# The second chunk of the up projection as four plain quadrants

**Profiler page.** One profiled execution on the slowest core, in us unless ns is written; L12 is line 12 of the kernel. 1 busy time (PEld: TensorE's weight loads), 2 busy tenths in 40 slices (PEclk: granted clock), 3 DMA queues, 4 the chain that ended last, 5 costly groups with the idle time before them and its releaser, 6 DMA issues.

```text
span 1471.7 us, 29170 instructions; the slowest of 8 cores (1462.4 to 1471.7 us)
## 1 busy us (share of the span) xinstructions
PE 1391.2 (95%) x10835; PEld 948.9 (64%) x10835; DVE 1025.8 (70%) x1680; ACT 531.4 (36%) x980; POOL 97.9 (7%) x149
## 2 busy tenths in 40 slices
PE   5899999999999997899989999999999999999996
PEld 2344444576678666777767777677767776666745
DVE  2167467545554468888887777788777777777877
ACT  3267450588872222222222222222222222222244
POOL 1111120000000000000000000000000000000000
PEclk9999999999999999999999999999999999999998
DMA  9986214304128301344443444444434444434436
GB/s 221 179 194 198 64 33 91 58 2 115 31 82 171 66 15 30 59 79 92 75 87 73 75 75 81 87 87 87 87 69 75 75 84 86 87 62 83 86 63 224
DMA packets 45484, 131.99 MB, mean 90 GB/s; under 512 B 4641, under 2 KB 13858, under 8 KB 45218
## 3 DMA queue, kind: packets, MB, share of 16 engines
q0 software_dynamic: 25200, 90.45, 33.8%
q1 hardware_dynamic: 19858, 38.63, 8.4%
q10 hardware_dynamic: 288, 1.05, 0.4%
HBM read 212.16 MB, written 8.39 MB: 150 GB/s over the span
## 4 chain that ended last, share of the span: by engine, by line
PE 76%; DVE 10%; DMA 6%; issue 4%; ACT 2%; DVEq 0%; POOL 0%; ACTq 0%; SPq 0%; POOLq 0%
PE psum L1002 32%; PE psum L1018 17%; PE psum L630 8%; PE psum L960 5%; PE psum L717 4%; PE psum L697 3%; PE psum L1069 3%; DMA arena<-xT_own 3%; DMA arena<-win 2%; PE psum L886 2%; DVE arena L1729 2%; DMA arena<-rope 1%; DVE arena L1732 1%; PE psum L755 1%; DVE arena L1672 1%
## 5 line engine op out<-in xcount | busy, mean ns | idle before, releaser
L1002 PE MATMUL psum<-arena 128*128 128x258 bf16 x4816 | 571.6, 275 | 15.6 <-DVE arena L1773 11.6
L1002 PEld LDWEIGHTS psum<-arena 128*128 128x128 bf16 x4816 | 471.4, 98 | 124.5 <-issue 21.6
L1018 PE MATMUL psum<-arena 128*128 128x512 bf16 x1152 | 276.0, 380 | 13.0 <-DVE arena L1739 10.8
L1323 ACT ACTIVATE arena<-arena 128x512 f32<-128x512 f32 x129 | 104.9, 813 | 460.3 <-DVE arena L1781 228.1
L630 PE MATMUL psum<-arena 128*128 128x512 bf16 (+1 forms) x864 | 192.5, 379 | 1.7 <-DMA arena<-win 1.7
L1018 PEld LDWEIGHTS psum<-arena 128*128 128x128 bf16 x1152 | 112.2, 98 | 118.5 <-issue 16.2
L630 PEld LDWEIGHTS psum<-arena 128*128 128x128 bf16 (+1 forms) x864 | 81.8, 97 | 95.3 <-issue 2.1
L1255 ACT ACTIVATE arena<-psum 128x1024 bf16<-128x1024 f32 x128 | 129.3, 1023 | 20.9 <-PE psum L697 14.9
L1746 DVE TENSOR_TENSOR arena<-psum,arena 128x512 f32<-128x512 f32 x160 | 109.6, 685 | 26.0 <-PE psum L1018 25.7
L1729 DVE SCALAR_TENSOR_TENSOR arena<-arena 128x512 f32<-128x512 f32 x129 | 96.1, 745 | 35.9 <-ACT arena L1323 35.9
L1732 DVE SCALAR_TENSOR_TENSOR arena<-arena 128x512 f32<-128x512 f32 x129 | 96.9, 751 | 14.5 <-DVE arena L1729 1.4
(11 more groups left out here) (168 smaller groups left out, 1380.4 us busy)
## 6 DMA issues: line engine op xcount, KB each, us to landing
arena<-wup POOLq DMA_DIRECT2D x44, 1024.0 KB, 7.6
arena<-wdn POOLq DMA_DIRECT2D x32, 512.0 KB, 8.7
arena<-xT_nat SPq DMA_DIRECT2D x16, 513.0 KB, 11.0
arena<-win POOLq DMA_DIRECT2D x4, 2048.0 KB, 23.2
arena<-xT_oth SPq DMA_DIRECT2D x16, 512.0 KB, 4.9
arena<-wout POOLq DMA_DIRECT2D x4, 2048.0 KB, 21.6
arena<-xT_own SPq DMA_DIRECT2D x14, 513.0 KB, 10.1
arena<-rope SPq DMA_DIRECT2D x34, 128.0 KB, 4.5
```

The source lines that it names most:

```text
L1002: m = e.matmul(group(g)[:, h, :], weights[:, k, :], tokens[:, k, 256 * h:256 * h + 258], start=first and k == 0, stop=last and k == 7, ski ...
L1018: m = e.matmul(ps(6 + n % 2), w[:, j, c0:c0 + 128], actT[:, act_slot(cbase + j), t0:t0 + 512], start=j == 0, stop=j == nch - 1)
L1323: e.activation(quad_dst(quad), quad_src(c, quad)[:, :, 1:257], AF.Identity, bias=cb[:, ch:ch + 1], scale=cw[:, 3 * ch + 1:3 * ch + 2]).the ...
```

**Starting point.**

- time, median of 3: 1477.11 us (1476.91 to 1477.38)
- profiled execution, its own time: 1473.28 us
- span of its slowest core (core 4): 1471.7 us
- spans of the 8 cores: 1462.4 to 1471.7 us
- TensorE busy: 1391.2 us (95%)
- VectorE busy: 1025.8 us (70%)
- ScalarE busy: 531.4 us (36%)
- mean granted clock of TensorE, core 4: 0.989
- chain that ended last: TensorE 76%, VectorE 10%, DMA 6%, issue 4%, ScalarE 2%

**Task.**

```python
u2 = rmsnorm(h, norm2_g[l])
up = jnp.einsum('bsd,df->bsf', u2, w_up[l])                # (B, S, 2*D_FF), D=2048, D_FF=5632
up = depthwise_conv_centred(up, conv_w[l], conv_b[l])      # width 3 over the positions
gate, val = up[..., :D_FF], up[..., D_FF:]
h = h + jnp.einsum('bsf,fd->bsd', jax.nn.silu(gate) * val, w_down[l])
return rmsnorm(h, final_g)
```

**Patch.** Chunk 1 is now computed like chunk 0: four plain quadrants of 32 matmuls (128 in all) in the order 11, 12, 21, 22, in place of seven products of 16 (112 in all). It uses all four PSUM groups. Its weight sums are no longer made; the first weight sums are those of chunk 2. S1 and S2 are made in two parts: columns 0 to 171 ahead of the last third of the normalisation, the other 342 columns behind the first two convolutions of chunk 0. S4 moves behind the convolutions of chunk 0, S3 behind the last plain quadrant of chunk 1. The other edits count semaphores for the new start and put the silu of the first half of a plain chunk ahead of the taps of its second half.

```diff
-TAPS = [QUADS] + [("22", "11", "12", "21")] * (NCH - 1)
+NPLAIN = 2
+TAPS = [QUADS] * NPLAIN + [("22", "11", "12", "21")] * (NCH - NPLAIN)
...
 TensorE
+            for c in range(1, NPLAIN):
+                e.wait_ge(d_up[c % 2], 16 * (c // 2 + 1))
+                for quad in QUADS:
+                    i, j = int(quad[0]) - 1, int(quad[1]) - 1
+                    e.wait_ge(s_cv, conv_value(c - 1, quad))
+                    for k in range(16):
+                        for h in range(2):
+                            c0 = 514 * i + 256 * h
+                            m = e.matmul(group(QUADS.index(quad))[:, h, :], up_w[c % 2][:, 2 * (k // 8) + j, k % 8, :],
+                                         u2T[:, k, c0:c0 + 258], start=k == 0, stop=k == 15, skip_group_check=True)
+                    m.then_inc(s_m, 1)
...
-            for c in range(1, NCH):
+            for c in range(NPLAIN, NCH):
...
 ScalarE
-            for quad in QUADS:
-                e.wait_ge(s_m, product_value(0, quad))
-                tap(0, quad)
-            silu(0, "11")
-            silu(0, "21")
+            for c in range(NPLAIN):
+                for i in "12":
+                    for quad in (i + "1", i + "2"):
+                        e.wait_ge(s_m, product_value(c, quad))
+                        tap(c, quad)
+                    if (c, i) != (NPLAIN - 1, "2"):
+                        silu(c, i + "1")
...
 VectorE
-            weight_sums(1)
+            e.wait_ge(s_u2, U2_VALUE["edges"])
+            token_sum("S1", 0, 172)
+            e.wait_ge(s_ts, 1)
+            token_sum("S2", 0, 172)
             for k in range(16):
                 norm_part(2, k)
...
-            e.wait_ge(s_u2, U2_VALUE[(2, 15)])
-            e.tensor_tensor(S1, u_a[1][0], u_a[1][1], ALU.add).then_inc(s_ts, 1)
-            e.wait_ge(s_ts, 1)
-            e.tensor_tensor(S2, S1, u_a[0][0], ALU.subtract).then_inc(s_ts, 1)
             conv(0, "11")
             conv(0, "12")
+            e.wait_ge(s_u2, U2_VALUE[(2, 15)])
+            token_sum("S1", 172, 514)
+            e.wait_ge(s_ts, 3)
+            token_sum("S2", 172, 514)
             gated(0, 0)
-            e.wait_ge(s_m, product_value(0, "21"))
-            e.tensor_tensor(S3, u_a[0][0], u_a[1][0], ALU.subtract).then_inc(s_ts, 1)
             conv(0, "21")
             conv(0, "22")
-            e.tensor_tensor(S4, u_a[0][1], S2, ALU.subtract).then_inc(s_ts, 1)
-            for c in range(1, NCH):
-                if c > 1:
+            e.wait_ge(s_ts, N_SUMS["S2"])
+            token_sum("S4", 0, 514)
+            gated(0, 1)
+            conv(1, "11")
+            conv(1, "12")
+            weight_sums(NPLAIN)
+            gated(1, 0)
+            e.wait_ge(s_m, product_value(1, "22"))
+            token_sum("S3", 0, 514)
+            conv(1, "21")
+            conv(1, "22")
+            for c in range(NPLAIN, NCH):
+                if c > NPLAIN:
...
 the queue of the weights
-            e.wait_ge(s_m, product_value(0, "22"))
-            up_load(2)
-            for c in range(1, NCH):
+            for c in range(NPLAIN):
+                e.wait_ge(s_m, product_value(c, "22"))
+                up_load(c + 2)
+            for c in range(NPLAIN, NCH):
```

More of the change, by code:

```diff
@@ L226, with nth @@
 QUADS = ("11", "12", "21", "22")
-TAPS = [QUADS] + [("22", "11", "12", "21")] * (NCH - 1)
+NPLAIN = 2
+TAPS = [QUADS] * NPLAIN + [("22", "11", "12", "21")] * (NCH - NPLAIN)
 def product_value(c, name):
-    return QUADS.index(name) + 1 if c == 0 else 4 + 7 * (c - 1) + PRODUCTS.index(name) + 1
+    if c < NPLAIN:
+        return 4 * c + QUADS.index(name) + 1
+    return 4 * NPLAIN + 7 * (c - NPLAIN) + PRODUCTS.index(name) + 1
+N_SUMS = {"S2": 4, "S4": 5, "S3": 6}
+def nth(c):
+    return c - NPLAIN + 1
 def tap_value(c, quad):
@@ L242, in sum_value @@
 def sum_value(c, quad):
-    return 3 * (c - 1) + ("22", "12", "21").index(quad) + 1
+    return 3 * (c - NPLAIN) + ("22", "12", "21").index(quad) + 1
 N_DOWN = 32 * (len(BLOCKS) - 1)
@@ L476, in quad_src @@
         def quad_src(c, quad):
-            if c == 0:
+            if c < NPLAIN:
                 return group(QUADS.index(quad))
@@ L1028, in _ @@
                     down_tile(n)
-                if c == 1:
-                    e.wait_ge(s_ts, 2)
-                    e.wait_ge(s_cv, conv_value(0, "12"))
+                if c == NPLAIN:
+                    e.wait_ge(s_ts, N_SUMS["S2"])
+                    e.wait_ge(s_cv, conv_value(c - 1, "12"))
                 else:
                     e.wait_ge(s_quad, sum_value(c - 1, "12"))
-                e.wait_ge(s_tv, 2 * c)
+                e.wait_ge(s_tv, 2 * nth(c))
                 product(1, S2, T2, True, False)
-                if c == 1:
-                    e.wait_ge(s_ts, 3)
-                    e.wait_ge(s_cv, conv_value(0, "21"))
+                if c == NPLAIN:
+                    e.wait_ge(s_ts, N_SUMS["S3"])
+                    e.wait_ge(s_cv, conv_value(c - 1, "21"))
                 else:
                     e.wait_ge(s_quad, sum_value(c - 1, "21"))
-                e.wait_ge(s_tp, 2 * c - 1)
+                e.wait_ge(s_tp, 2 * nth(c) - 1)
                 product(2, S3, w[:, 1], True, False)
@@ L1044, in _ @@
                     down_tile(n)
-                e.wait_ge(s_u2s, c)
+                e.wait_ge(s_u2s, nth(c))
                 product(1, S1, T1, False, False)
@@ L1048, in _ @@
                     down_tile(n)
-                e.wait_ge(s_m1, c)
+                e.wait_ge(s_m1, nth(c))
                 product(0, u_a[0][1], w[:, 2], False, True)
@@ L1052, in _ @@
                     down_tile(n)
-                if c == 1:
-                    e.wait_ge(s_ts, 4)
+                if c == NPLAIN:
+                    e.wait_ge(s_ts, N_SUMS["S4"])
                 e.wait_ge(s_quad, sum_value(c, "22"))
@@ L1058, in _ @@
                     down_tile(n)
-                e.wait_ge(s_ws, c)
-                e.wait_ge(s_tp, 2 * c)
+                e.wait_ge(s_ws, nth(c))
+                e.wait_ge(s_tp, 2 * nth(c))
                 product(2, u_a[1][1], T4, False, True)
@@ L1341, in _ @@
                 e.wait_ge(s_m, product_value(c, "m1"))
-                if c > 2:
+                if c > NPLAIN + 1:
                     e.wait_ge(s_cv, conv_value(c - 2, "12"))
                 e.activation(m1s[c % 2], group(0), AF.Copy).then_inc(s_m1, 1)
-                if c > 1:
-                    silu(c - 1, "21")
+                silu(c - 1, "21")
                 e.wait_ge(s_quad, sum_value(c, "22"))
@@ L1704, in weight_sums @@
                 e.wait_ge(d_up[c % 2], 16 * (c // 2 + 1))
-                if c > 1:
+                if c > NPLAIN:
                     e.wait_ge(s_m, product_value(c - 1, "m5"))
                 e.tensor_tensor(T1, w[:, 1], w[:, 0], ALU.subtract).then_inc(s_tv, 1)
-                e.wait_ge(s_tv, 2 * c - 1)
+                e.wait_ge(s_tv, 2 * nth(c) - 1)
                 e.tensor_tensor(T2, w[:, 3], T1, ALU.subtract).then_inc(s_tv, 1)
@@ L1712, in fourth_sum, with token_sum @@
             def fourth_sum(c):
-                if c > 1:
+                if c > NPLAIN:
                     e.wait_ge(s_m, product_value(c - 1, "m4"))
-                e.wait_ge(s_tv, 2 * c)
+                e.wait_ge(s_tv, 2 * nth(c))
                 e.tensor_tensor(T4, up_w[c % 2][:, 2], T2, ALU.subtract).then_inc(s_tp, 1)
-            weight_sums(1)
+            def token_sum(name, c0, c1):
+                a11, a12, a21, a22 = (u_a[i][j][:, :, c0:c1] for i in range(2) for j in range(2))
+                s1, s2, s4 = (t_[:, :, c0:c1] for t_ in (S1, S2, S4))
+                out, a, b, op = {"S1": (s1, a21, a22, ALU.add), "S2": (s2, s1, a11, ALU.subtract),
+                                 "S4": (s4, a12, s2, ALU.subtract), "S3": (a21, a11, a21, ALU.subtract)}[name]
+                e.tensor_tensor(out, a, b, op).then_inc(s_ts, 1)
+            e.wait_ge(s_u2, U2_VALUE["edges"])
+            token_sum("S1", 0, 172)
+            e.wait_ge(s_ts, 1)
+            token_sum("S2", 0, 172)
             for k in range(16):
```

**Forecast.** VectorE was taken to set the pace in the first chunks; chunk 3's first sum would come 8 to 9 us earlier and the lead would last, so 1477.1 - 8.6 = 1468.5 us, between 1465.5 and 1472.5.

**Outcome.** Change in run time: -0.65%.

| | before | after |
|---|---|---|
| time, median of 4 | 1477.01 us (1476.00 to 1477.38) | 1466.70 us (1465.69 to 1470.02) |
| ratio of the two, 95% interval | | 0.9935 (0.9918 to 0.9953) |
| profiled execution, its own time | 1473.28 us | 1470.02 us |
| first quadrant of chunk 0 to first tile of the down projection, median of the 8 cores | 75.3 us | 67.6 us |
| from there to the last block of the down projection | 765.1 us | 766.2 us |

A forecast was written before the change was run, and what follows sets the result against it.

The forecast's parts named there:

- 128 matmuls without a stop at the full clock: Chunk 1: TensorE would run all its matmuls without waiting, from 571.5 to about 586 us.
- the sum at the head of chunk 2: First accumulator sum of chunk 2, after S3 (2.3 us) and two convolutions (3.0 us): to begin near 591.4 us.
- one turn of 15 to 16 us: From chunk 2's first accumulator sum at 591.4 us to chunk 3's at 606.4 to 607.4, against 615.43 before.
- 8 to 9 us for the stage: First chunks: chunk 3's first accumulator sum would come this much earlier than its 615.43 us before.
- the lead would reach the end nearly whole: From chunk 4 on nothing differs, so the early gain carries through: 1477.1 - 8.6 = 1468.5 us.
- The way to the other side: Denser start lowers the later clock by 0.015 over 830 us: about 12 us, giving 1481 us; slower by over 0.2%: 0.03.
- three accumulator sums off VectorE: Chunk 1: part of the VectorE work said to be removed, along with three weight sums and T4.
- The three weight sums of chunk 1: Counted among the work the change takes off VectorE, with T4 and three accumulator sums.
- taking S1 and S2 (4.6 us) away from in front of the first convolutions: Chunk 0's convolutions no longer stand behind these sums; first two groups are free by 568.9 us, before TensorE needs them.
- the low clock: TensorE in chunk 1 before: granted 0.79, partly its lower level, 16 matmuls taking 2.71 us in place of 1.9.

**Why the prediction was right.**

The main cause: in the first chunks of the kernel before, VectorE, not TensorE, set the pace, and a plain chunk 1 takes work of VectorE and waits between the two engines off the path. In the 49.5 us between the end of the normalisation and the first accumulator sum of chunk 3, on the core shown in the profiles (core 4), VectorE has 5.5 us less to do and 3.6 us less to wait for. Some 4 of the 5.5 us are T4 and the accumulator sums of chunk 1; 1.3 are the part of S1 and S2 (the sums of token halves) that is now made ahead of this stretch. TensorE's 16 additional matmuls (1.8 us) fall into time in which it stood, but they are not wholly off the path, as VectorE waits 1.76 us for the last matmul of the plain chunk. The plain chunk with S1 and S2 left whole and in their old place gave a ratio of 0.9950 (0.9932 to 0.9967), against 0.9935 for the full change; S1, S2 and the silu moved without the plain chunk gave 0.9991 (0.9981 to 1.0002). With seven VectorE instructions put back into the plain chunk, 6.9 of 9.6 us of the gain were lost, part of it through the clock, which fell behind the new wait.

Point by point:

- It said that chunk 1 would run 128 matmuls without a stop at the full clock, from 571.5 to about 586 us. They ran in 14.38 us, from 571.05, at a granted clock of 1.00.
- It said that the sum at the head of chunk 2 would begin near 591.4 us, and that of chunk 3, one turn of 15 to 16 us later, at 606.4 to 607.4. Measured on the same core: 590.79 and 605.85, with chunk 0 begun 0.3 us sooner; the turn was 15.06 us.
- It said 8 to 9 us for the stage. That core gained 9.3, the eight cores 7.7 in the median of one execution each. Over the runs the mean span of the eight cores went from 1471.1 to 1462.3 us, 8.8 us (medians over 23 and 4 runs, which were taken apart from each other). The time of the slowest core fell by 10.3 us. The forecast gain was 8.6 us, 1.7 short and inside the 7 to 12 us of the interval. The forecast was read off the core with the longest stage of the eight before (77.9 us, two turns of 32.94 us together where the median core had 31.1), so 8 to 9 us was right for that core and too much for the median one; with 7.7 the sum would have given 1469.3 us. Where the whole time gained the 1 to 3 us beyond the 7.7 is not shown.
- It said that the lead would reach the end nearly whole. From the first tile of the down projection to its last block the cores took 765.1 us before and 766.2 after; single cores of the same kernel lie up to 5 us apart there (761.6 to 766.6 after), so a loss of 1 us isn't shown.
- The way to the other side, a lower clock later by 0.015, did not come: between 700 and 1300 us, in stretches of 100 us, the granted clock of the cores was 0.97 to 1.00 before and 0.98 to 1.00 after.
- It counted three accumulator sums off VectorE; a chunk of seven products has five. VectorE runs 7 instructions fewer in all: three weight sums, T4 and five accumulator sums less, and two parts of S1 and S2 more. The forecast time did not use this count.
- Two things that it counted among the causes weigh less than it reads. The three weight sums of chunk 1 lay ahead of the normalisation, where VectorE had time; the first parts of S1 and S2 now take their place, 1.85 us for 2.1. They paid nothing by themselves, only by the place they left. And taking S1 and S2 (4.6 us) away from in front of the first convolutions brings little: in the kernel with the plain chunk that left them there TensorE waited 0.77 us, a wait of 1.76 us of VectorE behind the plain chunk shrank to 0.31, and the stage was 1.0 and 2.2 us longer in two executions.
- It read the low clock as a sign of the waits and priced it only inside "one turn of 15 to 16". Matmuls without use in the waits of the kernel before, which held the clock at 1.00, gave 3.5 us (0.9976, 0.9965 to 0.9986), but only 1.2 of the 7.7 us of the stage in the median of the traced cores. So a sixth to a third of the gain is the clock that comes back when the waits go. The rest is VectorE's work and the waits between the engines: with the clock held at 1.00 the old order still took 74.1 us for the stage, 6.4 more than the changed kernel. The split is approximate, as both interact.

The Trainium skill, TensorE: Matmul & The Clock Gate, section "A second HAM failure mode: psum-queue depth-cycling", tells of a kernel whose short idle spells between groups of matmuls make the clock swing between its two levels, at a cost in throughput. The trace agrees: before, with waits of 0.8 to 3.1 us between products, the granted clock of a core was 0.79 to 0.97 in stretches of 16 us, and 16 matmuls took 2.71 us in place of 1.94.

**What to carry to other kernels.**

A scheme that saves products (Strassen-Winograd here) pays in additions on another engine and in waits between the engines. At the start of a pipeline, where that engine still has one-off work to do and there is no other work for TensorE, a plain product can be the cheaper one: count what the additions delay, not the products. A wait of TensorE can cost more than its length: behind one of 4.48 us the granted clock was 0.79, and 128 matmuls took 17.50 us in place of 14.90. That was in the changed kernel with seven subtractions put into the plain chunk; there 3.9 us of VectorE delay became 6.5 us on the core. Price a new VectorE delay with both.

**What the runs showed of the hardware that was not expected.**

- The clock can fall without a long wait just before it. At the end of the normalisation TensorE gets one matmul per 0.49 us, waiting 0.21 to 0.22 us for each. Before and after there were four such waits, and the 49 matmuls behind them took 5.56 us on all cores. In the two kernels that moved S1 and S2 without the plain chunk, the normalisation came later behind other VectorE work and there were six; the same 49 then took 7.2 us on one core of eight in the one and on four in the other, and 5.56 us on the rest. So six such waits do not always do it, and what decides is not shown.
- A chain of dependent VectorE instructions costs more than their busy time: five subtractions of 128x1024 that each waited for the one before took 3.87 us, 0.77 each, where one takes 0.69 and independent ones start 0.60 us apart; with a pause in between, seven took 5.7 us.
- With TensorE kept at the full clock, the eight cores agree within 0.3 us on the length of the stage (74.0 to 74.3 us); in the kernel before they spread over 3.1 us (74.8 to 77.9). The spread of the cores in this stage goes with the clock.
